# Moving the end of a fused decoder layer: vector work taken off GpSimd, an embedding product moved ahead, and the last gate product in two column pieces

## The chip, the cores and the metric

The kernel runs on all 8 cores of one Trainium2 chip. Each core runs the same program without talking to the others and writes the 128 tokens that it owns. The metric is the device time in microseconds of the slowest core, lower is better. Runs before: 1229.25 us in the median of three (1228.2 to 1356.95).

## The reference

One layer of a decoder, 1024 tokens, width 1024, in fp32:

```
h = x + 1/2 * SwiGLU_1(rms(x))
n = rms(h); z = n @ W_in                  # RWKV-7 heads and a chunked gMLP group
h = h + concat(rwkv_out, sgu_out) @ W_out
h = h + 1/2 * SwiGLU_2(rms(h))            # D_FF = 2816
h = h + sigmoid(rms(h) @ W_gate) * (p @ W_ple)
out = rms(h)
```

`rwkv_out` is the recurrence's output, normalised per head (`yc`), times a gain, plus a bonus, times a gate. `p` is 256 wide, W_gate is 1024x1024, W_ple is 256x1024.

## The kernel before

Each core computes the first FFN and the state part of the recurrence for all tokens up to its own, and from there on only its own 128 tokens. What the change touches is the end: the last outputs of the recurrence (in the span from some 1000 us on), the output projection, and the "tail" (second FFN, gate, final norm).

**Order.** Each engine has its own program. The mixing part follows the list STEPS, which `mixing_order` writes out by hand (lines 89 to 172); the tail follows the list TAIL (lines 274 to 293). Each engine walks both lists and does what the step's name means for it, in that order, so a step that waits holds up all behind it on its engine. PSUM banks are dealt out in the order of the steps (`Banks`, `bank_uses`).

**End of the mixing part.** `own_outputs` on DVE (from line 2350) subtracts the mean per head from the outputs `yc`, has ACT square them, takes the variance, waits for GpSimd's power of -1/2 (line 1104), multiplies per head (L2366), multiplies by the gain and adds the bonus (both L2370). The gain and bonus were multiplied by the gate on GpSimd (`affine_outputs`) well before. PE turns `yc` (`turn_y`, L1498), ACT copies the result to `y_out`, and PE does the last half of the output projection (`out_rwkv`, on L1120 like most products); the other half (`out_sgu`, `out_more`) was done before. `add_out` on DVE adds both column halves to `h_own` (L2377).

**Exact products.** A weight w is split into a high part of reduced precision (ACT, `split_high`, L1881) and a low part w - high (`make_low`, L689); a product is then three matmuls: high by high, low by high, high by low (`split_products`). Weights come in units of 2 MiB (128x4096 fp32): w_out in 2 units, then w1, w3 and w2 for six groups of 512 hidden columns (the last of 256), then gate 0, w_ple and gate 1, in the order of TAIL_UNITS. The SP engine issues their loads (`load_tail`, L861) into a ring of six places plus one; a load waits until the unit six before it has been used (`unit_used`), and the seventh waits for `add_out`, so it starts when both halves are added (with the load of the final gains ahead of it, L930). Each unit is split in two pieces. The low parts are DVE's, except three that POOL_LOWS (line 272) gives to GpSimd: both of the first unit and the second of the next.

**Tail.** TAIL is: turn h (L1511) and scale it to nH and nL (L1864, L2411); for each group the products `up` (w1, w3), SiLU and product to `up_hid`, turn it (`turn_hid`, L1536), hidden high part on ACT (`down_copy`, L1897) and low part on DVE (`hidden_low`, L2427), `down` into two PSUM banks; then turn h for the gate, `gate 0`, `gate 1`, `final`. Splits are put two products ahead. The split of the last unit (gate 1) stands just ahead of `("turn_hid", NG - 1)` (line 290), so on ACT and DVE the last group's hidden copy comes behind it. After each turn of h, DVE also takes the mean square (`mean_square`), and GpSimd makes the root (L1101).

**Gate.** For each column half n, PE does the 24 matmuls of `own_matmul` and then `ple(n)`, p by w_ple in plain fp32 (2 matmuls that the profile shows as 4 records). ACT takes the sigmoid; DVE multiplies by the p product out of PSUM (L2440) and adds to h_own (L2445); ACT squares and sums the half (L1903). `final` on DVE adds the sums (L2450, L2452), multiplies by the gains (L2455), GpSimd makes the root, ACT scales half 0 (L1909) and DVE half 1 (L2458), and SP stores both halves, one after the other, when both are done (L934).

## Time and profile before

| | |
|---|---|
| median of 3 runs | 1229.25 us |
| profiled execution, its own time | 1229.11 us |
| its span (slowest core, core 6) | 1227.3 us |
| spans of the 8 cores | 1209.9 to 1227.3 us |
| mean granted TensorE clock, core 6 | 0.954 |
| PE busy | 1137.9 us (93%) |
| DVE / ACT / GpSimd busy | 731.1 / 404.1 / 126.2 us |

The span runs from the first to the last instruction of a core. Busy times of engines overlap. Times of single rows are microseconds from the start of the span. A busy PE is not PE at its peak: the granted clock is either 1.00 (2.4 GHz) or 0.50 (1.2 GHz), and a matmul record is longer than the distance to the next one. In a row, "idle before <- X" means that the engine stood idle for that long and that X released it.

### The profile page before, as it was taken

Reading aid. Unit: us, or ns where it says so; the run is one execution under the profiler, and the core shown is the slowest. Engines: PE = TensorE matmul, PEld = TensorE weight load, DVE = VectorE, ACT = ScalarE, POOL = GpSimd, SP = SyncE. Lnnn points to the kernel's source line nnn. Section 1 sums busy time; section 2 is a strip of 40 time slices with the busy share of each in tenths; the row PEclk is TensorE's granted clock in tenths of the full one; section 3 lists DMA queues with packets and bytes.
Section 4 is the critical chain, followed back from the end, with each engine's and each line's share of the span. In section 5 each row is a group of like instructions: output and inputs, shape, how many; then the busy total and the mean of one; then the engine's idle time right before and its main releaser. Section 6 shows DMA issues by size and latency. Waiting matters only on the chain. (4 is left out here: it accounts for less than half of the span.)

```text
span 1227.3 us, 15323 instructions; the slowest of 8 cores (1209.9 to 1227.3 us)
## 1 busy us (share of the span) xinstructions
PE 1137.9 (93%) x6120; PEld 930.8 (76%) x6120; DVE 731.1 (60%) x918; ACT 404.1 (33%) x498; POOL 126.2 (10%) x100
## 2 busy tenths in 40 slices
PE   2599999999999999999999999998899999789956
PEld 0477888888888887888888876676889999557854
DVE  6987676576766755342233545377668524559763
ACT  5333222332222312221213425235222243148651
POOL 0000000000000000000001333334303001420000
PEclk9799999999999999999999999999789799889988
DMA  7012322223222227522312201000255224969960
GB/s 218 17 52 69 104 86 86 69 73 133 86 86 69 85 82 247 187 86 86 120 48 73 84 27 52 18 1 35 44 147 153 69 37 122 293 197 319 317 233 17
DMA packets 70311, 132.78 MB, mean 108 GB/s; under 512 B 29017, under 2 KB 33113, under 8 KB 67554
## 3 DMA queue, kind: packets, MB, share of 16 engines
q1 hardware_dynamic: 67760, 124.40, 31.9%
q10 hardware_dynamic: 2482, 7.41, 1.8%
q8 instruction: 49, 0.80, 0.3%
q14 instruction: 20, 0.16, 0.1%
HBM read 116.59 MB, written 15.20 MB: 107 GB/s over the span
## 5 line engine op out<-in xcount | busy, mean ns | idle before, releaser
L1124 PE MATMUL psum<-b_high,up_high 128*128 128x512 f32 x616 | 242.3, 393 | 12.0 <-DVE b_low L2069 8.8
L1125 PE MATMUL psum<-b_low,up_high 128*128 128x512 f32 x616 | 241.2, 392 | 0.0
L1126 PE MATMUL psum<-b_high,up_low 128*128 128x512 f32 x616 | 241.1, 391 | 0.0
L1124 PEld LDWEIGHTS psum<-b_high,up_high 128*128 128x128 f32 x616 | 116.7, 189 | 37.3 <-issue 9.5
L1124 PE MATMUL psum<-unit_high,down_high 128*128 128x512 f32 x352 | 137.2, 390 | 1.4 <-DVE down_low L2130 1.4
L1125 PE MATMUL psum<-unit_low,down_high 128*128 128x512 f32 x352 | 136.9, 389 | 0.0
L1126 PE MATMUL psum<-unit_high,down_low 128*128 128x512 f32 x352 | 136.9, 389 | 0.0
L1125 PEld LDWEIGHTS psum<-b_low,up_high 128*128 128x128 f32 x616 | 116.8, 190 | 24.4 <-issue 0.2
L1126 PEld LDWEIGHTS psum<-b_high,up_low 128*128 128x128 f32 x616 | 116.6, 189 | 24.6
L1630 ACT ACTIVATE up_high<-up_full 128x1024 fp32r<-128x1024 f32 (+1 forms) x66 | 76.8, 1194 | 176.3 <-DVE up_full L2089 136.3
L2095 DVE TENSOR_TENSOR up_low<-up_full,up_high 128x1024 fp32r<-128x1024 f32 (+1 forms) x66 | 90.4, 1397 | 2.5 <-ACT up_high L1630 0.4
L2130 DVE TENSOR_TENSOR down_low<-down_full,down_high 128x1024 fp32r<-128x1024 f32 (+1 forms) x24 | 27.3, 1136 | 94.7 <-ACT down_high L1630 94.7
L689 DVE TENSOR_TENSOR low_slot<-slot,high_slot 128x2048 fp32r<-128x2048 f32 (+1 forms) x35 | 72.0, 2104 | 14.1 <-ACT high_slot L1881 13.9
L2117 DVE TENSOR_TENSOR stage<-psum,stage 128x512 f32<-128x512 f32 x70 | 48.0, 686 | 52.4 <-PE psum L1126 35.1
L1124 PEld LDWEIGHTS psum<-unit_high,down_high 128*128 128x128 f32 x352 | 66.1, 188 | 15.9 <-DVE down_low L2130 1.8
L1630 ACT ACTIVATE down_high<-down_full 128x1024 fp32r<-128x1024 f32 (+1 forms) x24 | 23.8, 990 | 163.6 <-DMA down_full<-in_ffn_w 163.6
L1125 PEld LDWEIGHTS psum<-unit_low,down_high 128*128 128x128 f32 x352 | 66.1, 188 | 13.8
L1126 PEld LDWEIGHTS psum<-unit_high,down_low 128*128 128x128 f32 x352 | 66.1, 188 | 13.6
L1881 ACT ACTIVATE high_slot<-slot 128x2048 fp32r<-128x2048 f32 (+1 forms) x38 | 65.3, 1775 | 20.6 <-DMA slot<-in_ffn_w 17.3
L2140 DVE SCALAR_TENSOR_TENSOR hT<-psum,hT 128x512 f32<-128x512 f32 x48 | 32.9, 687 | 57.0 <-PE psum L1126 57.0
L974 POOL COPY h_own<-state_space 128x512 f32<-128x512 f32 x1 | 0.7, 673 | 643.7 <-ACT state_space L1703 643.7
L1115 PE MATMUL psum<-aH,wH 128*128 128x512 f32 x144 | 58.5, 406 | 0.8 <-ACT rs L1712 0.8
(300 smaller groups left out, 1857.8 us busy)
## 6 DMA issues: line engine op xcount, KB each, us to landing
slot<-in_ffn_w SPq DMA_DIRECT2D x15, 2048.0 KB, 18.2
up_full<-in_ffn_up SPq DMA_DIRECT2D x44, 512.0 KB, 3.7
unit_full<-hid_scr SPq DMA_DIRECT2D x11, 1024.0 KB, 5.9
hid_scr<-stage SPq DMA_DIRECT2D x10, 1024.0 KB, 3.8
down_full<-in_ffn_w SPq DMA_DIRECT2D x16, 512.0 KB, 3.6
raw<-in_w_in ACTq DMA_DIRECT2D x13, 512.0 KB, 4.3
raw<-in_w_in SPq DMA_DIRECT2D x9, 512.0 KB, 4.1
xs<-in_xT SPq DMA_DIRECT2D x8, 512.0 KB, 14.3
```

Source lines behind the costliest of these rows:

```text
L689: return engine.tensor_tensor(lows[place][:, part], slots[place][:, part], high[:, part].bitcast(F32), ALU.subtract)
L974: pool.tensor_copy(mix_sums[:, h, :], mix_sq[n % 2]).then_inc(norm["summed"], 1)
L1115: pe.matmul(acc, wH[:, wat:wat + P], actH, start=first, stop=False)
L1124: pe.matmul(acc, weights_high, high, start=first, stop=False)
L1125: pe.matmul(acc, weights_high, low, start=False, stop=False)
L1126: return pe.matmul(acc, weights_low, high, start=False, stop=last)
L1630: return act.activation(dst, src, ACT.Copy).then_inc(sem, 1)
L1881: act.activation(high_of(n)[:, part], slots[place_of(i)[0]][:, part], ACT.Copy).then_inc(t["high"], 1)
L2095: dve.tensor_tensor(up_low[w][:, part, :], up_full[w][:, part, :], up_high[w][:, part, :].bitcast(F32), ALU.subtract).then_inc(ffn["low"], 1)
L2117: dve.tensor_tensor(tile_of(v, out), psum[:, BANK[v, p], :], tile_of(v, other), ALU.add).then_inc(ffn["read"], 1)
L2130: dve.tensor_tensor(down_parts(down_low, i), down_parts(down_full, i), down_parts(down_high, i).bitcast(F32), ALU.subtract).then_inc(down_ ...
L2140: dve.scalar_tensor_tensor(out=hk, in0=psum[:, BANK[c, k, h], :], scalar=0.5, in1=hk, op0=ALU.mult, op1=ALU.add).then_inc(ffn["added"], 1)
```

## The change

Five things are changed.

1. POOL_LOWS is gone. DVE makes the three low parts: the first unit's two ahead of `add_out`, the next unit's first piece between the two additions, its second behind the turn of h.
2. In `own_outputs` the gain multiplication comes first, then the product with the root, then the bonus.
3. w_ple is no longer a unit of the ring. It is loaded in two halves behind p_own (in mixing step `own_gate`) to places that are free by then, and both p products are new steps ahead of `y_turn`; ACT drains them to SBUF (`keep_ple`).
4. The split of the last unit comes behind `("turn", "ple")`. That unit is loaded and split in two column halves instead of two halves of rows, and gate 1 runs as two products of 256 columns, with sigmoid, product, addition, gain and square for each piece of columns (0 to 511, 512 to 767, 768 to 1023).
5. The gains are multiplied in as pieces get ready; after the root only the scaling is left. ACT scales half 0 and issues its store, DVE scales half 1 and SP issues that store.

```diff
-                    ("y_turn",), ("out_rwkv",)]
+                    ("ple", 0), ("ple", 1), ("y_turn",), ("out_rwkv",)]
...
-    TAIL_UNITS += [("w_ple_gate", 0), ("w_ple", 0), ("w_ple_gate", 1)]
+    TAIL_UNITS += [("w_ple_gate", 0), ("w_ple_gate", 1)]
...
-    POOL_LOWS = [(0, 0), (0, 1), (1, 1)]
...
-        if step == ("turn_hid", NG - 1):
+        ahead.append(step)
+        if step == ("turn", "ple"):
             ahead.append(("split", len(SPLIT_TAIL) - 1))
-        ahead.append(step)
...
+    PIECES_OF = {0: [slice(0, NB)], 1: [slice(0, NB // 2), slice(NB // 2, NB)]}
...
+                if i == len(TAIL_UNITS) - 1:
+                    for e, ready in enumerate((unit_ready[place], last_ready)):
+                        part = slice(e * NB // 2, (e + 1) * NB // 2)
+                        sp.dma_start(unit_shape(i, slots[place])[:, :, part], unit_source(i)[:, :, part]).then_inc(ready, 16)
+                    return
...
-                    sp.dma_start(p_own[:], io["pT"].rearrange("(k p) t -> p k t", p=P)).then_inc(p_ready, 16)
+                    sp.dma_start(p_own[:], io["pT"].rearrange("(k p) t -> p k t", p=P)).then_inc(ple_ready, 16)
+                    for n in range(2):
+                        sp.dma_start(w_ple[n], io["w_ple"].rearrange("(k p) c -> p k c", p=P)[:, :, half(n)]).then_inc(ple_ready, 16)
...
-            for q in range(2):
-                sp.wait_ge(t["result"], 2)
-                sp.dma_start(out[:, half(q)], result[:, half(q)]).then_inc(stored, 16)
+            sp.wait_ge(t["result_dve"], 1)
+            sp.dma_start(out[:, half(1)], result[:, half(1)]).then_inc(stored, 16)
...
-            for n, e in POOL_LOWS:
-                split_low(n, e)
...
+            def gate(n):
+
+                high, low = split_views("w_ple_gate", n)
+                for q, part in enumerate(PIECES_OF[n]):
+                    to = claim((("gate", n), q))[:, 0:part.stop - part.start]
+                    for k in range(KD):
+                        if n == 1 and k == 0:
+                            split_wait(pe, "w_ple_gate", n, q)
...
+            def keep_ple(n):
+                drain((("ple", n), 0), ple_out[n])
...
             def final():
-                sum_half(1)
+                sum_part(2)
                 act.wait_ge(t["rstd"], 3)
                 act.wait_ge(t["gained"], 1)
-                act.activation(result[:, half(0)], h_own[:, half(0)], ACT.Copy, scale=own_rstd[:]).then_inc(t["result"], 1)
+                act.activation(result[:, half(0)], result[:, half(0)], ACT.Copy, scale=own_rstd[:]).then_inc(t["result"], 1)
+                act.wait_ge(t["result"], 1)
+                act.dma_start(out[:, half(0)], result[:, half(0)]).then_inc(stored, 16)
...
+                dve.wait_ge(m["y_affine"], 3)
+                dve.tensor_tensor(yc[:], yc[:], gn_g[:], ALU.mult).then_inc(m["y_fin"], 1)
                 dve.wait_ge(m["y_rs"], 1)
+                dve.wait_ge(m["y_fin"], 1)
                 dve.tensor_tensor(heads(yc[:]), heads(yc[:]), per_head(var[:]), ALU.mult).then_inc(m["y_fin"], 1)
...
+                    if n == 0:
+                        low_half(1, 0)
...
             for step in STEPS:
+                if step == ("out_rwkv",):
+                    split_low(0)
```

The new `gate_add` on DVE, for each piece of columns:

```
            def gate_add(n):
                for q, part in enumerate(PIECES_OF[n]):
                    i = LAST_PARTS.index((n, q))
                    at = last_part(i)
                    dve.wait_ge(drained((("gate", n), q)), nth((("gate", n), q)))
                    dve.wait_ge(drained((("ple", n), 0)), nth((("ple", n), 0)))
                    dve.tensor_tensor(gate_sig[n][:, part], gate_sig[n][:, part], ple_out[n][:, part], ALU.mult).then_inc(t["gated"], 1)
...
                    dve.tensor_tensor(h_own[:, at], h_own[:, at], gate_sig[n][:, part], ALU.add).then_inc(t["added"], 1)
...
                    dve.tensor_tensor(result[:, at], h_own[:, at], gain_rows[:, at], ALU.mult).then_inc(t["gained"], 1)
                    if i == 1:
                        dve.wait_ge(t["part_sum"], 2)
                        dve.tensor_scalar(own_ss[:], part_ss[:, 0:1], part_ss[:, 1:2], 1e-6 * D, ALU.add, ALU.add).then_inc(t["sum"], 1)
```

## Rows read from the trace of the kernel before

**Rows 1.** All cores: span of each, mean granted TensorE clock
```profile
core 1: 1221.9 us, clock 0.960
...
core 6: 1227.3 us, clock 0.954
```

**Rows 2.** Chain of waits, core 6, the tail: start us, us, what
```profile
1164.31 8.66 PE psum L1120 x48
1172.99 16.46 DMA slot<-in_w_ple_gate
...
1204.28 14.62 PE psum L1120 x56
```

**Rows 3.** Stretches: us, busy PE PEld DVE ACT POOL, PEclk, DMA share, GB/s
```profile
1140.00:1160.00 20.00, 20.00 (x94) 16.54 (x93) 15.04 (x9) 12.55 (x9) 0.00 (x0) 1.00 1.00 322
```

**Rows 4.** Timeline of DVE: start us, us, engine, line, operation [idle before <-releaser]
```profile
1066.01 4.99 DVE L2366 TENSOR_TENSOR yc<-yc,var 128x512 f32<-128x512 f32 x1 [1.77 <-POOL var L1104]
1071.11 4.80 DVE L2370 TENSOR_TENSOR yc<-yc,gn_g 128x512 f32<-128x512 f32 x1
1075.94 0.69 DVE L2370 TENSOR_TENSOR yc<-yc,gn_b 128x512 f32<-128x512 f32 x1
...
1182.64 4.49 DVE L689 TENSOR_TENSOR low_slot<-slot,high_slot 128x2048 fp32r<-128x2048 f32 x2 [1.60 <-ACT high_slot L1881]
...
1206.33 1.23 DVE L2385 TENSOR_TENSOR h_sq<-h_own 128x1024 f32<-128x1024 f32 x1
...
1218.99 0.69 DVE L2440 TENSOR_TENSOR up_silu<-up_silu,psum 128x512 f32<-128x512 f32 x1 [5.79 <-PE psum L1120]
```

**Rows 5.** Timeline of GpSimd
```profile
1065.95 9.41 POOL L689 TENSOR_TENSOR low_slot<-slot,high_slot 128x2048 fp32r<-128x2048 f32 x2
...
1096.99 2.54 POOL L1101 TENSOR_TENSOR own_rstd<-own_ss,neg_half 128x1 f32<-128x1 f32 x1 [10.24 <-DVE own_ss L2389]
...
1209.07 0.55 POOL L1101 TENSOR_TENSOR own_rstd<-own_ss,neg_half 128x1 f32<-128x1 f32 x1 [109.54 <-DVE own_ss L2389]
```

**Rows 6.** Timeline of PE
```profile
948.21 2.33 PE L1120 MATMUL psum<-x_up,nT 128*128 128x64 f32 x16 [0.99 <-DMA x_low<-xl_scr]
...
1025.63 2.00 PE L1120 MATMUL psum<-x_up,nT 128*128 128x64 f32 x16
...
1060.93 6.03 PE L1120 MATMUL psum<-slot,y_out 128*128 128x512 f32 x8
...
1078.55 9.21 PE L1120 MATMUL psum<-slot,y_out 128*128 128x512 f32 x16 [0.69 <-ACT y_out L1610]
...
1178.32 0.79 PE L1120 MATMUL psum<-high_slot,downH 128*128 128x512 f32 x1 [2.05 <-DVE downL L2427]
...
1181.84 0.39 PE L1120 MATMUL psum<-low_slot,downH 128*128 128x512 f32 x1
...
1196.43 0.79 PE L1120 MATMUL psum<-high_slot,downH 128*128 128x512 f32 x1 [10.54 <-DVE downL L2427]
...
1209.80 1.88 PE L1120 MATMUL psum<-slot,p_own 128*128 128x512 f32 x4
```

**Rows 7.** Timeline of ACT
```profile
1077.90 0.60 ACT L1610 ACTIVATE y_out<-psum 128x512 f32<-128x512 f32 x1 [10.99 <-PE psum L1498]
...
1180.62 3.72 ACT L1881 ACTIVATE high_slot<-slot 128x2048 fp32r<-128x2048 f32 x2 [1.50 <-DMA slot<-in_w_ple_gate]
...
1189.53 3.71 ACT L1881 ACTIVATE last_high<-slot 128x2048 fp32r<-128x2048 f32 x2 [5.19 <-DMA slot<-in_w_ple_gate]
```

**Rows 8.** Groups of DVE instructions by line and form, 1020 to 1055
```profile
L2291 DVE TENSOR_TENSOR state_plus<-state_plus,psum 128x256 f32<-128x256 f32 x5 | 2.1, 421 | 0.9 <-PE psum L1120 0.7
```

**Rows 9.** Timeline of SP's DMA issues
```profile
1013.90 0.46 SPq L801 DMA_DIRECT2D x_low<-xl_scr  x1
...
1223.43 1.06 SPq L934 DMA_DIRECT2D out<-h_sq  x2
```

**Rows 10.** Stretches, as in rows 3
```profile
952.00:966.00 14.00, 14.00 (x127) 13.23 (x122) 7.44 (x20) 3.18 (x7) 0.00 (x0) 0.50 0.24 37
```

More of the change, by code:

```diff
@@ L267, in build @@
             TAIL_UNITS += [("w2", j - 1)]
-    TAIL_UNITS += [("w_ple_gate", 0), ("w_ple", 0), ("w_ple_gate", 1)]
+    TAIL_UNITS += [("w_ple_gate", 0), ("w_ple_gate", 1)]
     RING, HIGH_SLOTS = 6, 3
-    POOL_LOWS = [(0, 0), (0, 1), (1, 1)]
-    SPLIT_TAIL = [i for i, (what, _) in enumerate(TAIL_UNITS) if what not in ("w_out", "w_ple")]
+    SPLIT_TAIL = [i for i, (what, _) in enumerate(TAIL_UNITS) if what != "w_out"]
     TAIL = [("turn", "ffn2")]
@@ L297, in build @@
             banks.add((step[:2], step[2]), FREE_BANKS)
-        for q in range({"turn": 2, "turn_hid": 1, "gate": 2}.get(step[0], 0)):
+        for q in range(len(PIECES_OF[step[1]]) if step[0] == "gate" else {"turn": 2, "turn_hid": 1}.get(step[0], 0)):
             banks.add((step, q), FREE_BANKS)
@@ L460, in build @@
         ysq = kn
+        w_ple = [rs[:], a_own[:].rearrange("p k c -> p (k c)")[:, 0:KP * NB].rearrange("p (k c) -> p k c", c=NB)]
+        ple_out = [w_ple[n][:, 0, :] for n in range(2)]
         after_raw = Space(nc, raw_at, sq_at)
@@ L635, in unit_shape @@
                 return store[:, 0:GROUP_COLS[j] // P * D].rearrange("p (f c) -> p f c", c=D)
-            if what == "w_ple":
-                return store[:, 0:KP * D].rearrange("p (k c) -> p k c", c=D)
             return store[:].rearrange("p (k c) -> p k c", c=NB)
@@ L697, in unit_used, with last_part @@
                 key = {"w_out": (("out_sgu", j), 0), "w1": (("up", j), 0), "w3": (("up", j), 1),
-                       "w_ple_gate": (("gate", j), 0), "w_ple": (("gate", 1), 1)}[what]
+                       "w_ple_gate": (("gate", j), len(PIECES_OF[j]) - 1 if what == "w_ple_gate" else 0)}[what]
                 engine.wait_ge(full(key), nth(key))
+        LAST_PARTS = [(n, q) for n in range(2) for q in range(len(PIECES_OF[n]))]
+        def last_part(i):
+            n, q = LAST_PARTS[i]
+            return slice(n * NB + PIECES_OF[n][q].start, n * NB + PIECES_OF[n][q].stop)
         def x_part(h, q):
@@ L1518, in split_products, with own_matmul @@
                 return mm(to, xH, wL, False, last)
-            def own_matmul(key, what, j, width, name):
+            def gate(n):
[5 more added lines that the diff above has]
+                            split_wait(pe, "w_ple_gate", n, q)
+                        elif n == 0 and k % (KD // 2) == 0:
+                            split_wait(pe, "w_ple_gate", n, k // (KD // 2))
+                        pe.wait_ge(t["n_ready"], KD + k + 1)
+                        done = split_products(to, nH[:, k, :], nL[:, k, :], high[:, k, part], low[:, k, part], k == 0, k == KD - 1)
+                    done.then_inc(full((("gate", n), q)), 1)
+            def own_matmul(key, what, j, width):
                 to = claim(key)[:, 0:width]
@@ L1556, in ple @@
             def ple(n):
-                key = (("gate", n), 1)
+                key = (("ple", n), 0)
                 to = claim(key)
-                unit_wait(pe, "w_ple", 0)
-                pe.wait_ge(p_ready, 16)
+                pe.wait_ge(ple_ready, 16 * 3)
                 for k in range(KP):
-                    done = mm(to, p_own[:, k, :], unit_view("w_ple", 0)[:, k, half(n)], k == 0, k == KP - 1)
+                    done = mm(to, p_own[:, k, :], w_ple[n][:, k, :], k == 0, k == KP - 1)
                 done.then_inc(full(key), 1)
@@ L1598, in _ @@
                 if step[0] == "gate":
-                    own_matmul((step, 0), "w_ple_gate", step[1], NB, "ple")
-                    ple(step[1])
+                    gate(step[1])
         @block.scalar
@@ L2447, in final @@
             def final():
-                dve.wait_ge(gain_ready, 16)
-                dve.wait_ge(t["half_sum"], 2)
-                dve.tensor_tensor(own_ss[:], half_ss[:, 0:1], half_ss[:, 1:2], ALU.add).then_inc(t["sum"], 1)
+                dve.wait_ge(t["part_sum"], 3)
                 dve.wait_ge(t["sum"], 3)
-                dve.tensor_scalar(own_ss[:], own_ss[:], 1.0 / D, 1e-6, ALU.mult, ALU.add).then_inc(t["mean"], 1)
-                for q in range(2):
-                    dve.tensor_tensor(h_own[:, half(q)], h_own[:, half(q)], gain_rows[:, half(q)], ALU.mult).then_inc(t["gained"], 1)
+                dve.tensor_scalar(own_ss[:], part_ss[:, 2:3], own_ss[:], 1.0 / D, ALU.add, ALU.mult).then_inc(t["mean"], 1)
@@ L2456, in final @@
                 dve.wait_ge(t["rstd"], 3)
[L2457 to L2458 removed]
+                dve.wait_ge(t["gained"], 3)
+                dve.tensor_scalar(result[:, half(1)], result[:, half(1)], own_rstd[:], None, ALU.mult).then_inc(t["result_dve"], 1)
             up_sums(0)
```

106 lines of the change are left out of this document (55 added, 51 removed).

## Prediction

> **What bounds the kernel now.** I read the view of all cores first, because only the slowest core counts: core 6 ends at 1227.3 us and the next group at 1221.9 [rows 1]. The profiled execution took 1229.11 us, so 1.8 us lie around its span; the median of the runs shown is 1229.25, the same within 0.14 us. Everything below is summed against 1227.3 and 1229.11.
>
> Next the chain of waits over the tail (the second FFN, the gate and the output). In it the reader sees one step that is neither a product nor a vector instruction: for 16.46 us from 1172.99 the end hangs on the load of the last unit, the second half of the gate weights [rows 2]. The table by stretches explains it: from 1100 to 1180 the DMA queues are full (share 1.00, 322 GB/s) and PE is busy throughout [rows 3]. So up to there the tail is a stream of loads that keeps pace with PE, and it begins when both halves of h_own have got the output projection: one later start shifts the whole stream. Then ACT waits 5.19 us for the last unit before it makes the hidden copy of the last FFN group [rows 7], and PE stands still for 10.54 us [rows 6].
>
> Ahead of the stream there is a second hole. The timeline of DVE shows two multiplications of 512 columns at 4.99 and 4.80 us, and the addition of the same form right behind them at 0.69 [rows 4]; GpSimd works from 1065.95 to 1075.36 on two of its three low parts, just as long as the two are slow [rows 5]. PE's output pieces before y end at 1066.96, and the last output product starts only at 1078.55 [rows 6].
>
> **The change, part by part.**
>
> *A. Start of the tail.* The three low parts leave GpSimd, so nothing of GpSimd's runs beside the y multiplications except the root of eight columns. The gain multiplication moves ahead of that root. After the variance, DVE needs 0.69 beside the root (which ends at about 1066.0), then 0.69 and 0.69: y is ready at 1067.4 instead of 1076.6, 9.2 us earlier. But two steps come in between. PE ends its output pieces at 1066.96 [rows 6] and now does both p products there: eight records, spaced as inside the four that take 1.88 us (0.43 each), 3.4 us, until 1070.4. The turn of y (four 128-column records, an estimate of 0.6 at full clock) ends at 1071.0. ACT must first drain the second p product (0.60, to 1071.0), then comes the high split of the first unit, which the program still puts ahead of the y copy: two pieces, 3.71 as in the row of the same form, to 1074.7; then the copy of y, 0.60 [rows 7]. The last output product starts at 1075.4 instead of 1078.55: **3.2 us**. The product itself I leave at 9.21, since it starts behind an idle PE both times. Bounds: 9.2 us if nothing of this were in the way, and a loss of 0.2 if the clock were low during the p products (3.4 us more). I take 3.2, since the output pieces before them end at full clock.
>
> DVE inherits three low parts of half a 4.49 us pair each, 6.8 us. Two end at about 1077.0, before its half of the product is there (1081, with eight of the 16 records at the low clock); the third fits between the two additions (eight records, 3.4 us) with 0.4 us to spare. Nothing of them is on the path; if that cover is gone, at most 2.3 us are. The load of w_ple (1 MiB) leaves the stream and is issued behind p_own, just ahead of the placing of the last chunk, which ends at 1014.35 [rows 9]. As it stood behind the first gate unit in the queue, its going doesn't bring that unit earlier. Its two SP issues of 0.45 us each stand ahead of that placing in SP's queue; PE takes up that chunk only at 1025.63 [rows 6], so they cost nothing unless the rival below comes in.
>
> *B. The wait for the last unit.* The split of that unit is moved behind the turn of h, so the hidden copy no longer stands behind it. What is late next is the split of the *first* gate unit: it lands at 1180.62, ACT takes 3.72 [rows 7], DVE ends its low parts at 1187.1 [rows 4], and the hidden low part behind it, 256 columns, takes 0.42 [rows 8]. PE starts the last down product at 1187.65 instead of 1196.43: 8.8 us. Its work before ends 10.54 us ahead of 1196.43, at 1185.9, so it stands idle for 1.8 us. Behind an idle time of 2.05 us the matmuls ran at the low level of 1.2 GHz for 3.5 us, eight of them (0.63 long), and then at 2.4 GHz (0.39 long; 1178.32 to 1181.84) [rows 6]; the twelve of this product ran all at 1.2 GHz before, 5.3 us. I take the nearest row, low for eight: 4.4 us, so 0.9 more. **9.7 us**; bounds 8.8 (all low) and 11.4 (all at full clock, 2.8 us).
>
> *C. Gate and output.* Call g the start of the first gate product, 1204.28 in the chain [rows 2]; the span ended at g+23.0. PE ends that product at g+5.5 (the four records of the first p product start at 1209.80 [rows 6]). The p products are gone from here, 3.8 us on PE. But the split of the last unit is now in this place: on DVE it comes behind the mean square (1.23 from 1206.33, a sum that I put as long, a small one; g+4.7) [rows 4] and its first low part takes 2.28, so the second gate product starts at g+7.05, not g+5.5. A column half must be split whole before its first matmul. 256-column matmuls take 0.13 each (48 in 8.66 us, of which 24 of 512 columns account for 5.5) [rows 2], so 48 of them take 6.0: the product ends at g+13.0, where the old one ended at g+12.9 (the 56 records end at g+14.6, and 1.7 of it is the second p product; the store was issued at g+19.15). The hoped gain of the p products is eaten by the split. What is left is the end. Vector instructions of 256 columns take 0.42 instead of 0.69 [rows 4, 8]. ACT's of 256 I put at 0.45 to 0.5, since its copy of 512 takes 0.60 [rows 7]. From the last matmul: sigmoid 0.5, the square of the middle piece 0.5 and the sum it feeds 0.2 (DVE waits for this sum before the last piece), product and addition 0.9, square 0.5, mean 0.2, GpSimd's root 0.6 (0.55 with DVE idle [rows 5]), scaling 0.75, semaphores 0.3: 4.4. The old way took 6.25 (g+12.9 to g+19.15). The stores were issued one behind the other, two issues in 1.06, some 0.65 us apart [rows 9]; two issuers save this. From the last issue to the end 3.2 were spent; I take 3.1. End at g+20.5: **2.5 us**, bounds 0 (the split later by one low part) and 4.
>
> The Trainium skill (Trainium Kernel Development and Optimization, Key Constraints) says that DMAs issued from several engines share the same 16 engines and that this saves issue time alone. By it the second issuer is worth these 0.65 us and nothing of the landing; the sum above doesn't change if the sentence is left out.
>
> **Sum:** 3.2 + 9.7 + 2.5 = 15.4 us. Span 1211.9, time **1213.7 us**, a ratio of 0.987.
>
> **Rivals.**
>
> *The slow multiplications stay slow.* They could come from the broadcast operand or from the loads that land meanwhile, and not from GpSimd. For: nothing in the rows parts these causes at that place. Against: the addition of the same form took 0.69, and GpSimd's root of one column took 2.54 us beside a low part of DVE and 0.55 alone [rows 5]. Then y is ready at 1076.6, A gives nothing, time 1216.9. The same time comes out if PE's clock is low during the p products. The skill's GPSIMD Engine Reference (Key points) names shared SBUF interfaces, with contention where a DVE instruction has two SBUF inputs. By that rule A holds, and the root for the second norm, now beside the last split, would take 2.5 instead of 0.55; DVE is busy with the split until g+9.3, so it costs nothing.
>
> *The clock falls in the gate.* PE now waits 1.5 us ahead of the second gate product. For: the 2.05 us row. Against: the waits of about 1 us in the tail left it at 2.4 GHz. Half speed for 3.5 to 5.3 us costs 1.8 to 2.7: time 1216.
>
> *Core 6 comes back to its group.* It alone waited 0.99 us for x_low at 948.21, behind which its clock was at 0.50 for all the 14 us from 952 with PE busy [rows 6, 10]. If this doesn't recur, another core ends last, 5.4 us earlier [rows 1]: 1208.3. Nothing in the change touches that place, but all times ahead shift a little.
>
> *The early w_ple load starts such a spell.* If its 1 MiB delays the placing of the last chunk past 1025, PE waits there as it did at 948, and the narrow matmuls up to 1059 can keep the low clock as they did there. Each microsecond of full-speed work done at half speed costs one; 34 lie there, so the worst is 1248, the precedent (7 to 8 us) gives 1222. It makes the kernel slower than before from 15.4 us on, twice the precedent. Against: placing is issued by 1014.35 and used at 1025.63 [rows 6, 9], and 1 MiB takes 3.3 us at 322 GB/s [rows 3].
>
> **How the numbers follow.** Forecast as summed 0.47; slow multiplications or low clock in the p products 0.15, time 1216.9; clock in the gate 0.15, 1216; core 6 back in its group 0.15, 1208.3; the early load 0.04, 1222 to 1248; the rest, 0.04, anything. The predicted time is the forecast's. The range of 1206 to 1221 takes in the first four with the bounds of B (1.7 us below, 0.9 above), and leaves out part of the last two and both bounds of A and C coming together. Two per cent, about what a measurement of this kernel can tell from no change, is 24.6 us: faster by more needs core 6's 5.4 and nearly every upper bound at once, 0.05; slower by more needs the worst of the early load, 0.03; within, 0.92.
>
> **What would show it.** The y multiplications at 0.69 us each, y turned near 1071, the y copy on ACT behind a 3.7 us split, the last output product at about 1075; PE idle for about 2 us ahead of the last down product and no ACT wait for gate weights later; about 1.5 us of PE idle ahead of the second gate product with a low part on DVE as its releaser; about 7.5 us from the last gate matmul to the end. The forecast is wrong if the y multiplications are still near 4.9, if the down product still waits for 10 us, if the stream's first load doesn't move with h_own, or if PEclk falls below 1.00 in a place where it didn't before.

## The result and the profile after

The changed kernel takes 1213.47 us (median of 10 runs) where the kernel before took 1237.07 on the same chip. The ratio is 0.9825, with a 95% interval of 0.9772 to 0.9877. So it is faster beyond the noise, while the interval leaves open whether by 2%. In some executions some cores run with a lower granted clock than the others; ratios leave out the executions that this slowed (where too few others are left, none is given), and the medians over cores below leave out the cores whose tail ran at a third level, 0.81 (cores 2 and 3 in before_lows_on_dve, where the end with them is at 154.3 and not 152.9, and cores 0 and 1 in after_split_before_drain, 139.9 and not 139.1). The forecast of 1213.7 against 1229.11 is a ratio of 0.987, inside the interval. The profiled execution took 1210.86 us with a span of 1209.1, and the forecast for the span was 1211.9.

The view of all cores, after, against [rows 1]. The slowest core is now core 7, and core 6 is back among the others.

```profile
core 6: 1197.5 us, clock 0.970
core 7: 1209.1 us, clock 0.965
```

The chain of waits, core 7, the tail, against [rows 2].

```profile
1074.21 10.22 PE psum L1135 x16
...
1160.42 14.69 DMA slot<-in_w_ple_gate
1175.19 1.93 ACT high_slot L1910
...
1182.09 4.60 PE psum L1135 x12
1190.89 1.24 DVE h_sq L2424
1192.15 1.23 DVE own_ss L2426
1193.49 2.30 DVE low_slot L697
1196.04 5.99 PE psum L1135 x48
```

The step on the load is still there, but it now hangs on the *first* gate unit and not on the last. Behind the first gate product stand three vector instructions instead of more PE work.

The start of the tail on DVE, against [rows 4]:

```profile
1064.59 0.68 DVE L2402 TENSOR_TENSOR yc<-yc,gn_g 128x512 f32<-128x512 f32 x1
1066.82 0.69 DVE L2405 TENSOR_TENSOR yc<-yc,var 128x512 f32<-128x512 f32 x1 [1.55 <-POOL var L1121]
1067.55 0.69 DVE L2407 TENSOR_TENSOR yc<-yc,gn_b 128x512 f32<-128x512 f32 x1
1071.98 4.49 DVE L697 TENSOR_TENSOR low_slot<-slot,high_slot 128x2048 fp32r<-128x2048 f32 x2 [3.74 <-ACT high_slot L1910]
```

On GpSimd, against [rows 5]:

```profile
1064.76 2.03 POOL L1121 TENSOR_TENSOR var<-var,neg_half 128x8 f32<-128x8 f32 x1 [10.19 <-DVE var L2400]
...
1193.64 2.55 POOL L1118 TENSOR_TENSOR own_rstd<-own_ss,neg_half 128x1 f32<-128x1 f32 x1 [97.46 <-DVE own_ss L2428]
```

On ACT, against [rows 7]:

```profile
1069.48 0.60 ACT L1637 ACTIVATE a_own<-psum 128x512 f32<-128x512 f32 x1 [1.12 <-PE psum L1135]
1069.97 3.70 ACT L1910 ACTIVATE high_slot<-slot 128x2048 fp32r<-128x2048 f32 x2
1073.57 0.59 ACT L1637 ACTIVATE y_out<-psum 128x512 f32<-128x512 f32 x1
...
1175.19 3.72 ACT L1910 ACTIVATE high_slot<-slot 128x2048 fp32r<-128x2048 f32 x2 [0.64 <-DMA slot<-in_w_ple_gate]
...
1189.25 3.73 ACT L1910 ACTIVATE last_high<-slot 128x2048 fp32r<-128x2048 f32 x2
```

On PE, against [rows 6]:

```profile
1067.56 1.88 PE L1135 MATMUL psum<-a_own,p_own 128*128 128x512 f32 x4
1069.28 0.60 PE L1513 MATMUL psum<-ident,yc 128*128 128x128 f32 x4
1074.21 10.20 PE L1135 MATMUL psum<-slot,y_out 128*128 128x512 f32 x16 [4.33 <-ACT y_out L1637]
...
1182.09 0.50 PE L1135 MATMUL psum<-high_slot,downH 128*128 128x512 f32 x1 [2.38 <-DVE downL L2468]
...
1182.94 0.63 PE L1135 MATMUL psum<-high_slot,downH 128*128 128x512 f32 x1
...
1186.30 0.39 PE L1135 MATMUL psum<-low_slot,downH 128*128 128x512 f32 x1
...
1196.04 0.36 PE L1135 MATMUL psum<-last_high,nH 128*128 128x256 f32 x1 [1.47 <-DVE low_slot L697]
```

The reader sees the forecast's marks one by one. The multiplications take 0.69 instead of 4.99 and 4.80. PE has turned y by 1069.9, and then ACT stands between the turn and the product for 4.33 us with the drain and the 3.70 us split. Ahead of the last down product PE is idle for 2.38 instead of 10.54. Ahead of the second gate product it is idle for 1.47.

All eight cores do the same work but come to the tail at different times, so I compare medians over the cores. They are counted from the start of the subtraction of the mean from yc, the last vector step before the change touches the tail.

| us from the mean's subtraction | before | after |
|---|---|---|
| last multiplication or addition on y ends | 14.8 | 6.0 |
| last output product starts | 16.7 | 12.4 |
| second addition to h_own ends | 26.7 | 22.6 |
| last down product starts | 132.3 | 118.4 |
| first gate product starts (g) | 139.6 | 123.7 |
| last gate matmul ends | 152.5 | 136.9 |
| end | 162.7 | 143.9 |

So the tail is 18.8 us shorter in the trace, against 15.4 forecast.

### The profile page after: what moved, and what is told of

Read it like the earlier page. It is cut to its first block and busy times, and to the rows that moved or that the text cites. A ratio compares the mean times of both kernels' runs of the same rounds, so it can differ in the third digit from the quotient of the medians.

```text
span 1209.1 us, 15403 instructions; the slowest of 8 cores (1190.8 to 1209.1 us)
## 1 busy us (share of the span) xinstructions
PE 1131.7 (94%) x6144; PEld 926.4 (77%) x6144; DVE 731.0 (60%) x924; ACT 405.4 (34%) x503; POOL 113.6 (9%) x97
## 5 line engine op out<-in xcount | busy, mean ns | idle before, releaser
L1657 ACT ACTIVATE up_high<-up_full 128x1024 fp32r<-128x1024 f32 (+1 forms) x66 | 76.8, 1194 | 175.6 <-DVE up_full L2125 136.7
L697 DVE TENSOR_TENSOR low_slot<-slot,high_slot 128x2048 fp32r<-128x2048 f32 (+1 forms) x38 | 78.8, 2117 | 16.0 <-ACT high_slot L1910 15.5
L1910 ACT ACTIVATE high_slot<-slot 128x2048 fp32r<-128x2048 f32 (+1 forms) x38 | 65.3, 1774 | 16.9 <-DMA slot<-in_ffn_w 12.6
## 6 DMA issues: line engine op xcount, KB each, us to landing
xs<-in_xT SPq DMA_DIRECT2D x8, 512.0 KB, 14.9
```

What stands on the lines that cost most here:

```text
L697: return engine.tensor_tensor(low, raw_part, high.bitcast(F32), ALU.subtract)
L1657: return act.activation(dst, src, ACT.Copy).then_inc(sem, 1)
L1910: act.activation(unit_half(n, e, high_of(n)), unit_half(n, e, slots[place_of(i)[0]]), ACT.Copy).then_inc(t["high"], 1)
```

## The experiments

Every kernel was run beside the kernel before on the same chip. A single core's end varies by up to 5 us, but where a kernel was profiled twice the medians of the end lie within 0.5 us (143.9 and 144.4, 136.8 and 136.7), while the point at which a core reaches the tail differs by 16 us between cores (1046.5 to 1062.7 in the profile after). That is why the verdicts on parts rest on milestones rather than on the total time.

### The low parts: contention or not

**before_lows_on_dve**: the kernel before, with the three low parts on DVE where the changed kernel makes them.

```
-    POOL_LOWS = [(0, 0), (0, 1), (1, 1)]
+    POOL_LOWS = []
...
+                if step == ("out_rwkv",):
+                    split_low(0)
```

> The kernel before with one edit: the three low parts of GpSimd go to DVE, in the places that the changed kernel gives them; the order of the y multiplications, the p products and the splits stay. Stretches are counted from the start of the mean subtraction on yc, medians over the 8 cores; in the kernel before the last output product starts 16.7 us after it and the span ends 162.7 us after it. Theory G (GpSimd's two-input work slows DVE's two-input work): both y multiplications take 0.69, y is ready at about 6.7 instead of 14.8, the last output product starts 8 us earlier (at 8.6 to 9.5), and the end comes 7 to 9 us earlier, time 0.993 to 0.995 of before. Rival L (the landing loads or the per-head operand slow them): at least the first stays near 5.0, and the product starts at 13 or later; time unchanged.

1225.71 us against 1228.54, a ratio of 0.9966 (0.992 to 1.0011), which the time alone can't tell from no change. DVE, core 1:

```profile
1058.53 0.69 DVE L2366 TENSOR_TENSOR yc<-yc,var 128x512 f32<-128x512 f32 x1 [1.77 <-POOL var L1104]
1059.33 0.69 DVE L2370 TENSOR_TENSOR yc<-yc,gn_g 128x512 f32<-128x512 f32 x1
1060.06 0.69 DVE L2370 TENSOR_TENSOR yc<-yc,gn_b 128x512 f32<-128x512 f32 x1
```

The broadcast operand and the loads are as in the kernel before and only GpSimd's work is gone, and the multiplications take 0.69. So GpSimd's work beside them is what made them slow, and the rival "slow multiplications stay slow" falls. In [rows 4, 5] the second of them ends at 1075.91, 0.55 us behind GpSimd's second low part (1075.36), and it takes 0.69 alone: it looks as if it had stood still until GpSimd was done. Without the p products ahead of it the last output product starts at 7.85 and takes 7.13 us, and the second addition ends at 15.8, 10.9 us earlier. At the end 9.8 of it are left (152.9). From the second addition to the last down product (taken core by core, then the median) it takes 107.1 instead of 104.9.

**after_lows_on_gpsimd**: the changed kernel with the same three low parts back on GpSimd.

```
+    POOL_LOWS = [(0, 0), (0, 1), (1, 1)]
...
+            for n, e in POOL_LOWS:
+                loaded(pool, SPLIT_TAIL[n])
+                make_low(pool, n, e).then_inc(t["low_pool"], 1)
...
```

> The changed kernel with the three low parts back on GpSimd. Theory: no change in the y multiplications (0.69 each), since ACT's high split of the first unit now stands behind the drain of the p products and so GpSimd has nothing to do while DVE multiplies; the low parts (4.5 each) run from 7.5 to 17 us after the mean subtraction, the third behind; end within 1 us of the changed kernel's 143.9. So in the changed kernel the move of the low parts would be worth nothing by itself. Rival (the low parts on GpSimd are slow enough to be late for the first tail products, or slow the additions to h_own): the end comes 2 us or more later.

One run, 1211.71 us. GpSimd and DVE, core 7:

```profile
1060.28 15.60 POOL L701 TENSOR_TENSOR low_slot<-slot,high_slot 128x2048 fp32r<-128x2048 f32 x3 [6.37 <-ACT high_slot L1917]
```

```profile
1054.67 0.69 DVE L2414 TENSOR_TENSOR yc<-yc,gn_b 128x512 f32<-128x512 f32 x1
1068.01 0.69 DVE L2421 TENSOR_TENSOR h_own<-h_own,psum 128x512 f32<-128x512 f32 x1 [12.65 <-PE psum L1142]
1068.91 2.53 DVE L701 TENSOR_TENSOR low_slot<-slot,high_slot 128x2048 fp32r<-128x2048 f32 x1 [0.21 <-DVE h_own L2421]
```

The y instructions meet nothing of it: the last of them starts at 1054.67 and GpSimd starts only at 1060.28, because ACT's high part comes behind the drains of the p products. The end lies at 144.9 against 143.9. A collision comes later, and there GpSimd pays: its three subtractions take 15.60, where three at the 4.5 of one alone would be 13.5, while DVE's low part at 1068.91 takes 2.53 instead of 2.3. So in the changed kernel it isn't the engine of the low parts that keeps the multiplications fast; the place of the p products and of ACT's split does it as well.

### ACT's split ahead of y, and where the p products belong

**after_split_before_drain**: the changed kernel, with ACT making the first high part before it drains the p products.

```
-                if step == ("y_turn",):
+                if step == ("ple", 0):
                     split_high(0)
```

> The changed kernel with one edit: ACT makes the high part of the first tail unit ahead of the drains of the two p products (where it is idle after the squares of y) instead of behind them. Counted from the mean subtraction on yc, medians over cores. Theory S (the last output product starts late because this split stands between the turn of y and its copy): the product starts at 8.5 to 9.5 instead of 12.4, the second addition is done at 17 to 19 instead of 22.6. How much reaches the end is open: if the stream of loads behind it simply shifts, the end comes at 139.5 to 140.5 instead of 143.9; if the ring's earlier loads are still landing by then (in the kernel before with the lows on DVE 2.6 of 10.9 us were given back before the last down product), at 141 to 142.5. Time 0.978 to 0.981 of before. Rival: the start of the product is set by PE's clock or by the p products, and stays at 12 or later.

1224.75 us beside 1254.61 for the kernel before, without a ratio. ACT and then PE, core 3:

```profile
1050.34 3.69 ACT L1910 ACTIVATE high_slot<-slot 128x2048 fp32r<-128x2048 f32 x2
1053.94 0.58 ACT L1637 ACTIVATE rs<-psum 128x512 f32<-128x512 f32 x1
1055.21 0.60 ACT L1637 ACTIVATE a_own<-psum 128x512 f32<-128x512 f32 x1 [0.69 <-PE psum L1135]
1055.73 0.60 ACT L1637 ACTIVATE y_out<-psum 128x512 f32<-128x512 f32 x1
```

```profile
1055.06 0.63 PE L1513 MATMUL psum<-ident,yc 128*128 128x128 f32 x4
1056.38 7.13 PE L1135 MATMUL psum<-slot,y_out 128*128 128x512 f32 x16 [0.69 <-ACT y_out L1637]
```

The wait of PE falls from 4.33 to 0.69, and the product from 8.83 (the median) to 7.13. In the changed kernel the granted clock is 0.50 for some 3 us of the product on seven cores and for 6 on core 7 (whose product takes the 10.20 above); here it is 1.00 throughout. Milestones (cores 2 to 7): product 7.4, second addition 15.4, last down product 113.5, end 139.1. So 7.2 us at the second addition become 4.9 at the down product and 4.8 at the end.

**after_p_products_in_gate**: the changed kernel with both p products back behind the gate products, read from PSUM (the early load stays).

```
-                    ("ple", 0), ("ple", 1), ("y_turn",), ("out_rwkv",)]
+                    ("y_turn",), ("out_rwkv",)]
...
                 if step[0] == "gate":
                     gate(step[1])
+                    ple(step[1])
...
```

> The changed kernel with the two p products put back behind the two gate products on PE (their weights still loaded early, DVE reads them from PSUM). Theory: the start of the last output product comes at 8 to 9 instead of 12.4, because neither the p products nor a late high split stand ahead of the copy of y; in the gate the first p product fills PE's 1.5 us wait for the low part, so first to last gate matmul stays at 13.2 to 13.4; behind it the second p product holds up the last piece by 1.7, from last matmul to the end 8.7 instead of 7.0. End at 141 to 143.5 instead of 143.9, so moving the p products ahead was worth nothing or less. Rival (the p products were the gain of the gate stage): first gate matmul to end 22 us or more.

1227.74 us beside 1254.61. The product starts at 7.4 and the second addition ends at 17.1; the gate, from g to the end, takes 22.6 instead of 20.2, and the end lies at 142.5, 1.4 us *before* the changed kernel's 143.9. So the move of the p products earns 2.4 in the gate and costs more than that at the start of the tail, until ACT's split is moved as well (139.1).

**after_old_y_order**: the order of the y multiplications of before, the root's product first.

```
+                dve.wait_ge(m["y_rs"], 1)
+                dve.tensor_tensor(heads(yc[:]), heads(yc[:]), per_head(var[:]), ALU.mult).then_inc(m["y_fin"], 1)
                 dve.wait_ge(m["y_affine"], 3)
+                dve.wait_ge(m["y_fin"], 1)
                 dve.tensor_tensor(yc[:], yc[:], gn_g[:], ALU.mult).then_inc(m["y_fin"], 1)
-                dve.wait_ge(m["y_rs"], 1)
-                dve.wait_ge(m["y_fin"], 1)
-                dve.tensor_tensor(heads(yc[:]), heads(yc[:]), per_head(var[:]), ALU.mult).then_inc(m["y_fin"], 1)
```

> The changed kernel with the product by the root ahead of the gain multiplication, as before. Theory: y is ready 0.7 us later (6.7 instead of 6.0 after the mean subtraction), and nothing follows, since the last output product waits for ACT's split; its start stays within 0.5 us of 12.4 and the end of 143.9. Rival (y is on the path): 0.7 later from there on.

One run, 1245.7 us beside 1245.96. y is ready at 6.39 instead of 5.97, and the earliest cores start the output product at 10.99 in both kernels (medians 12.8 and 12.4, which follow the end of the output pieces ahead of it). The new order is worth 0.4 at y and nothing behind it.

### The last gate unit

**before_late_split**: the kernel before, with the split of the last unit behind the turn of h, and nothing else.

```
-        if step == ("turn_hid", NG - 1):
-            ahead.append(("split", len(SPLIT_TAIL) - 1))
         ahead.append(step)
+        if step == ("turn", "ple"):
+            ahead.append(("split", len(SPLIT_TAIL) - 1))
```

> The kernel before with one edit: the split of the last gate unit stands behind the second turn of h instead of ahead of the last hidden turn. Theory (the wait for that unit is the hole, and the first gate unit's split is what is late next): the idle time of PE ahead of the last down product falls from about 10.5 to about 2 us; from the second addition to h_own to the start of that product 105.6 becomes 96 to 97 us; the second gate product now waits for its first low part, which w_ple and the later landing don't delay, and the p product of half 0 fills that wait, so the gate stage stays at 23.0. End 9 to 12 us earlier, time 0.991. Rival (the stream of loads is the bound whatever the order): the wait moves to the split behind the turn and at most 3 us are gained.

1220.41 us, a ratio of 0.9916 (0.9871 to 0.9962): faster, by less than 2%. The start is as before (second addition at 27.4), the last down product starts at 123.0, and the end lies at 151.2, 11.5 us earlier. By itself this edit of three lines gives more than the low parts did by themselves (9.8).

**after_early_split**: the changed kernel with the split back behind the last turn of the hidden rows.

```
+        if step == ("turn_hid", NG - 1):
+            ahead.append(("split", len(SPLIT_TAIL) - 1))
         ahead.append(step)
-        if step == ("turn", "ple"):
-            ahead.append(("split", len(SPLIT_TAIL) - 1))
```

> The changed kernel with the split of the last gate unit put back ahead of the last hidden turn, all else as changed. Theory: ACT waits for the last unit again, now 3 us shorter than before since w_ple (1 MiB) no longer lies ahead of it; PE idles 6 to 8 us ahead of the last down product, down product all at the low clock, but the second gate product then has no wait ahead of it: that stretch from first gate matmul to last falls from 13.2 to about 11.6. Net 6 to 7 us later than the changed kernel, ratio to before 0.988. Rival (the gain of 9.8 us came from the stream, not from the order): the stretch from the second addition to the last down product stays within 2 us of 95.8.

1212.92 us, a ratio to the kernel before of 0.9889 (0.9848 to 0.993). ACT, core 3:

```profile
1173.03 3.73 ACT L1910 ACTIVATE high_slot<-slot 128x2048 fp32r<-128x2048 f32 x2 [0.60 <-DMA slot<-in_w_ple_gate]
1176.65 1.90 ACT L1910 ACTIVATE last_high<-slot 128x2048 fp32r<-128x2048 f32 x1
1178.73 1.91 ACT L1910 ACTIVATE last_high<-slot 128x2048 fp32r<-128x2048 f32 x1 [0.18 <-DMA slot<-in_w_ple_gate]
1180.55 0.37 ACT L1927 ACTIVATE downH<-psum 128x256 fp32r<-128x256 f32 x1
```

Two things had been one. The 5.19 us that ACT waited for the last unit [rows 7] are gone here too (0.18); what remains is the work of splitting. From the second addition to the last down product it takes 104.9 before, 100.9 here and 96.0 in the changed kernel. The later split is worth 4.9. The 4.0 ahead of it fit w_ple, which no longer stands in the stream ahead of that unit (1 MiB, 3.3 us at the 322 GB/s of [rows 3]), but the unit also lands in two halves here and the start of the tail is the changed one, and no run takes w_ple alone. Both edits shorten one and the same wait, and before_late_split takes all of it alone (95.4). The late split isn't free: in the gate, g to the last matmul takes 11.5 here and 13.2 in the changed kernel, since DVE need not split there. The end lies at 148.7 against 143.9, so the late split is worth 4.7 in this kernel, less than the 6 to 7 expected.

**after_gate_whole**: the changed kernel with the second gate product, and all behind it, in one piece of 512 columns.

```
-    PIECES_OF = {0: [slice(0, NB)], 1: [slice(0, NB // 2), slice(NB // 2, NB)]}
+    PIECES_OF = {0: [slice(0, NB)], 1: [slice(0, NB)]}
...
```

> The changed kernel with the second gate product and all behind it as one piece of 512 columns; its unit is still loaded and split in two column halves. Theory: PE waits for both low parts (g+9.3 instead of g+7.05) and runs 24 matmuls of 512 columns in 5.5, so the last matmul ends at g+14.9 instead of g+13.2; behind it the sigmoid, product, addition and square work on 512 columns, 1.2 us more less the two small steps of the middle piece, so 7.0 becomes 7.3 to 8. First gate matmul to end 22 to 22.7 instead of 20.2. Rival (the pieces cost as much as they save): within 0.5 us of 20.2.

1232.91 us beside 1254.61. From g to the last matmul 16.6 us (median) where 14.9 was expected. PE at the second gate product, core 1 and then core 5, and the stretches around it on core 1:

```profile
1187.50 0.77 PE L1135 MATMUL psum<-last_high,nH 128*128 128x512 f32 x1 [3.70 <-DVE low_slot L697]
...
1214.69 0.47 PE L1135 MATMUL psum<-last_high,nH 128*128 128x512 f32 x1 [3.69 <-DVE low_slot L697]
```

```profile
1187.00:1189.00 2.00, 1.50 (x4) 1.24 (x5) 1.86 (x4) 0.00 (x0) 0.00 (x0) 0.53 0.00 0
1189.00:1191.00 2.00, 2.00 (x7) 1.62 (x6) 0.38 (x1) 0.00 (x0) 0.00 (x0) 0.62 0.00 0
1191.00:1195.00 4.00, 3.60 (x16) 2.63 (x14) 0.00 (x0) 0.37 (x1) 0.00 (x0) 1.00 0.00 0
```

Behind the wait of 3.70 us core 1 runs at the lower level (PEclk, the third number from the end, is 0.53 and 0.62 and then 1.00), and so, at once or a little later, do six others; behind the 1.47 us wait of the two-piece form no core does. On core 5 the clock stayed at 1.00 behind the same wait, and there it takes 15.1 from g to the last matmul. From g to the end it takes 24.3 (median) instead of 20.2: the column pieces are worth 4.1, and by core 5 some 1.5 of them are this clock.

**after_one_issuer**: the changed kernel with both stores issued by SP.

```
-                act.wait_ge(t["result"], 1)
-                act.dma_start(out[:, half(0)], result[:, half(0)]).then_inc(stored, 16)
...
+            for q in range(2):
+                sp.dma_start(out[:, half(q)], result[:, half(q)]).then_inc(stored, 16)
```

> The changed kernel with both stores issued by SP. Theory: the second store is issued 0.65 us later, and the span ends 0.5 to 0.9 later: last matmul to end 7.5 to 7.9 instead of 7.0. Rival (the end waits for something else, or both stores wait for the slower scaling and so cost more): 7.0, or above 8.2.

1226.15 us beside 1245.96. SP, core 7:

```profile
1199.33 0.83 SPq L956 DMA_DIRECT2D out<-h_sq  x2
```

From g to the end 20.44 (median) against 20.21: the second issuer is worth 0.23 us, not 0.65. The two issues take 0.83 together here, against 1.06 in [rows 9], the row from which the 0.65 was read.

### A better version

**after_split_drain_act_mean**: as after_split_before_drain, and the mean square of h ahead of the gate goes from DVE (1.23 and 1.23) to ACT, as two squares of half the columns with their sums, so that DVE can start its low parts at once.

```
+                if step == ("split", len(SPLIT_TAIL) - 1):
+                    for n in range(2):
+                        act.wait_ge(t["added"], 4)
+                        act.activation(h_sq[:, half(n)], h_own[:, half(n)], ACT.Square,
+                                       accum_out=ms_ss[:, n:n + 1]).then_inc(t["ms_part"], 1)
...
-                if step == ("turn", "ple"):
-                    mean_square(1)
```

> As the run with the split ahead of the drains, and one edit more: the mean square of h ahead of the gate is made by ACT (two squares with sums) behind the last split's high parts, and DVE only adds the two sums behind its low parts. Theory W (the second gate product waits for its first low part because DVE's mean square of 2.6 us stands ahead of it): the stretch from first to last gate matmul falls from 13.2 to 11.5 to 11.8, as it was 11.5 with the early split; from the last matmul to the end 7.0 as before; end 1.5 us ahead of the run without this edit. Risk: the second root comes 2 us later, and the first sigmoid with it; this costs nothing as long as it is ready before DVE needs it. Rival (PE waits for ACT's high part or the clock falls there): the stretch stays at 13.

1221.81 us beside 1254.61. DVE, core 3, around the last split:

```profile
1168.22 2.40 DVE L2456 SCALAR_TENSOR_TENSOR nL<-psum,vecs,nH 128x128 fp32r<-128x128 f32 x8 [0.92 <-ACT nH L1895]
1171.17 4.49 DVE L698 TENSOR_TENSOR low_slot<-slot,last_high 128x2048 fp32r<-128x2048 f32 x2 [0.55 <-ACT last_high L1911]
```

DVE's low parts now wait for ACT's high part alone and no longer stand behind the mean square. From g to the last matmul 11.45 instead of 13.18, and the end at 136.8, 7.1 before the changed kernel.

**improved_again** (the same kernel) and **after_again** (the changed one) on one chip:

> The changed kernel with ACT's first high split ahead of the drains and the mean square ahead of the gate on ACT, timed beside the changed kernel. Both edits were worth 7 us in the trace (136.8 against 143.9 from the mean subtraction to the end), so the time should be 0.994 of the changed kernel and 0.975 to 0.98 of before. Rival (what is gained in the tail is lost on the slowest core by its clock ahead of it): no difference between the two.

> The changed kernel unchanged, beside the improved one on the same chip. Expected: ratio to before 0.98 to 0.987, from the mean subtraction on yc to the end 143 to 145 in the median of the cores, as in its first profile (143.9).

The improved kernel took 1222.96 us (median of 7), a ratio to the kernel before of 0.9819 (0.9785 to 0.9854); the changed one 1240.25 beside 1245.96, without a ratio. The milestones repeat: end at 136.7 and 144.4. The 7 us are plain in the trace. The time doesn't show them: 0.9819 is a little outside the 0.975 to 0.98 expected, and beside the 0.9825 measured for the changed kernel on another chip it doesn't part the two, so the rival of no difference in time isn't excluded.

## Why the prediction was right, and where its terms were off

The total was inside its range and the main mechanisms came in as told, but the clock of the last down product went another way on five cores, and two of the three terms, A and B, were too small by 1 to 2 us. That the median of 1213.47 lies so near the 1213.7 is luck: the forecast starts from 1229.11, and the kernel before has a median of 1237.07 on the chip of the result. The ratio and the milestones are the fair measure.

*A, the start of the tail: forecast 3.2, measured 4.3* at the start of the output product and 4.1 at the second addition. The mechanism is the forecast one, with ACT's split between the turn of y and the product. Part of the difference is the state of the cores when they come there: the output pieces took 4.64 us on core 7, where core 6 had needed 6.03 [rows 6]. "The product itself I leave at 9.21" held in the median (9.2 before, 8.8 after) and not on core 7 (10.20, most of it at the low clock). The root for the second norm took 2.55 beside a low part of DVE, as forecast, and was hidden. The Trainium skill (GPSIMD Engine Reference, Key points) puts contention between the two engines on DVE instructions with two SBUF inputs; the trace agrees, with this 2.55 and with the multiplications.

*B, the wait for the last unit: forecast 8.8 up to the start of the down product and 0.9 behind it, measured 8.9 (104.9 to 96.0) and 2.5.* The wait went where it was said to go, to the split of the first gate unit. The idle time ahead of the product was 2.38 on core 7 (2.0 in the median) against 1.8 forecast. The term that was off is "low for eight". On core 7 eight matmuls ran at the low level (0.63 long, the last 0.54), from 1182.94, but five of the eight cores didn't go through it. PE, core 3 and then core 5:

```profile
1170.75 0.50 PE L1135 MATMUL psum<-high_slot,downH 128*128 128x512 f32 x1 [1.64 <-DVE downL L2468]
...
1171.33 0.39 PE L1135 MATMUL psum<-low_slot,downH 128*128 128x512 f32 x1
...
1181.21 0.50 PE L1135 MATMUL psum<-high_slot,downH 128*128 128x512 f32 x1 [2.70 <-DVE downL L2468]
```

Four of the five had waited 1.6 us, core 5 2.70; the three that ran low had waited 2.38, 2.73 and 2.87. So the length of the wait alone doesn't say whether the clock falls: "the nearest row" was one of two outcomes, and the forecast's upper bound for B, all at full clock, was the other.

From the last down product to g it takes 5.2 on these five and 6.8 on the other three, against 7.7 before (median); the forecast had subtracted 0.9. From the second addition to g, the cores that ran low need 103.2 to 103.6, against 112.2 to 113.0 on seven cores before (median 112.9): some 9.4, the forecast within 0.3. The five others need 100.6 to 102.3, up to 12.3 less. The slowest core was one of the three. Core 6, against which the sum was made, had needed 115.7, 2.8 more than the median core. So the rival "core 6 back in its group" came in in part: no core had its spell of half clock at 952, nor its long stream. It didn't bring the whole 5.4 us, since the slowest core still reached the tail at 1062.3 (core 6: 1061.8).

*C, gate and output: forecast 2.5, measured 2.8* (23.0 to 20.2). The second product ended at g+13.2 (forecast 13.0, before 12.9): the split did eat what the p products freed. The end came 7.0 behind the last matmul (forecast 7.5), though the second issuer gave 0.23 and not 0.65; the ACT instructions of 256 columns at 0.41 to 0.48, inside or below the "0.45 to 0.5", and the first pieces' gains and sums being done while PE still worked, may make up for it; no run parts these. The Trainium skill (Trainium Kernel Development and Optimization, Key Constraints), by which a second issuer saves issue time alone, agrees with that 0.23.

*The rivals.* The clock didn't fall in the gate: the 1.47 us wait left it at 2.4 GHz on all cores, and behind the 3.7 us of after_gate_whole it did fall on seven of eight. The forecast had argued from "waits of about 1 us in the tail"; up to the last group those of the kernel before are 0.5 to 0.7 us, so the argument was weaker than it reads. The prediction also has three small slips that change nothing: three low parts are 6.7 us and not 6.8, the upper bound of B is 11.3 and not 11.4, and PE wasn't busy throughout up to 1180 but waited 2.05 us ahead of 1178.32 [rows 6]. The w_ple load started no spell: SP issues it at 1005.85 and 1006.36 and the placing of the last chunk from 1011.01 to 1014.33, and PE shows no wait there. Such spells come without it too: in after_old_y_order core 6 waited 0.83 us for x_low at 970.42, long before this load, ran at a granted clock of 0.50 from 972 to 1025, and ended 31 us behind the next core.

On the slowest cores of the two profiled executions, core 6 before and core 7 after, the sum closes: A 3.8, B 12.1 (115.7 to 103.6), C 2.8, less 0.4 for the later start, 18.2 in all, from 1227.3 to 1209.1. Of the 2.8 us beyond the forecast 2.4 are in B: the 2.8 us of core 6 that didn't recur, less 0.3.

What stays open is why an earlier start of the tail is given back in part. From the second addition to the last down product the medians are 104.9 before and 107.1 in before_lows_on_dve, 96.0 in the changed kernel and 97.1 in after_split_before_drain, and in the second of each pair the tail starts 11 or 7 us earlier. Stretches of the kernel before (core 1, from 17.8 to 29.8 us after the mean's subtraction) and of before_lows_on_dve (core 1, 17.6 to 29.6):

```profile
1077.00:1083.00 6.00, 6.00 (x12) 2.58 (x11) 0.69 (x1) 2.43 (x2) 3.42 (x1) 0.77 0.67 272
1083.00:1089.00 6.00, 4.91 (x21) 3.10 (x20) 2.94 (x9) 3.50 (x9) 1.09 (x1) 1.00 0.20 45
```

```profile
1072.00:1078.00 6.00, 6.00 (x28) 4.92 (x27) 5.60 (x8) 3.78 (x3) 0.00 (x0) 1.00 0.89 204
1078.00:1084.00 6.00, 6.00 (x28) 4.99 (x27) 5.62 (x5) 2.81 (x3) 2.54 (x1) 1.00 1.00 320
```

Before, the queues run dry for a while ahead of the stream (share 0.20); with the earlier start they don't, and the loads are the limit from the outset. That fits, but no run took it apart, and an earlier start isn't always paid for: in after_split_drain_act_mean and improved_again the tail starts over 5 us earlier than in the changed kernel (second addition at 17.3 and 16.9), and the stretch is 95.4 in both.

## What to carry to other kernels

When a split or a drain is put into an engine's order ahead of a short step on the path, ask what stands behind it: here moving one split gave 11.5 us of the tail, and moving another ahead of two drains gave 4.8 more than the change had. Work taken off the end and put where an engine seems free must be charged with all that it puts in front of the next step: the p products saved 2.4 us in the gate and cost more at the start. Where the slowest core is decided by when each core comes to the changed place, parts of 1 to 7 us are read from milestones over all cores, with the time only as the frame.

## What the runs showed of the hardware

- A DVE multiplication of 128x512 from two SBUF operands takes 0.69 us alone and 4.80 to 4.99 beside a GpSimd subtraction of 128x2048 that had begun before it; an addition with one operand in PSUM kept its 0.69 beside GpSimd's 15.60 us of such subtractions.
- GpSimd's root of one column takes 0.54 alone and 2.55 beside DVE's low part.
- Behind PE waits of 1.47 and 1.64 us the clock stayed at 2.4 GHz. Behind 2.38 it fell to 1.2 GHz for eight matmuls (0.63 us long instead of 0.39), behind 2.70 on another core it didn't; behind 3.7 it fell on seven of eight cores.
- Two stores issued by one engine instead of two end 0.23 us later.
